# A transformer block: attention's first steps, product slots and the router's columns in another order

## The chip, the cores and the metric

The kernel runs on one core of a Trainium2 chip, as one launch. The metric is the device time of that core in microseconds (us); lower is better. All data are 32-bit floats.

## The reference

The reference is one block of a transformer over 256 positions of width 2048. It has six modulation vectors, a mixer of windowed attention and a gated MLP, and a layer of 16 experts of which each token takes two. Cut to what matters:

```python
mod = silu(c) @ w_ada + b_ada                     # 2048 x 12288
sh1, sc1, gt1, sh2, sc2, gt2 = split(mod, 6)
a = rms_norm(h, g_mix_pre) * (1 + sc1) + sh1
z = a @ w_in                                      # 2048 x 3584: q, k, v, u, v of the gated MLP
y = concat([rms_norm(window_attention(rope(q), rope(k), v, sink), g),
            rms_norm(spatial_gating(u, v), g)])
h = h + gt1 * rms_norm(y @ w_out, g_mix_post)     # w_out 2048 x 2048
f = rms_norm(h, g_ffn_pre) * (1 + sc2) + sh2
w = routing(f @ w_router)                         # one group of four, two experts in it
y = sum over 16 experts of w_e * (silu(f @ w_gate[e]) * (f @ w_up[e])) @ w_down[e]
h = h + gt2 * rms_norm(y, g_ffn_post)
```

## The kernel before

Every engine runs a stream of instructions that was written out by hand. Streams meet at semaphores only, and within an engine nothing overtakes anything, so an instruction that waits holds back all behind it.

**Weights** come as loads of 2 MB into a ring of six slots of SBUF. Slots 0 to 3 carry the modulation matrix: its columns are cut into twelve halves, n = 0 to 11, of 1024 columns, and half n comes as four loads, one to each of slots 0 to 3. Here a load is called (n, s). SyncE issues them in that order, each when its slot has been given back (`slot_free`). Slots 4 and 5 carry `w_in` and `w_out` in chunks of 512 columns, m = 3 to 10, each as two loads: (first half of the rows) in slot 4, (second half) in slot 5. GpSimd issues those. From m = 7 on it is `w_out` (`WIN` is 7, `WOUT` is 4). After the last chunk the same slots and the buffer `A` take the experts' weights, in the order of use, from SyncE's queue.

**VectorE** (`products(n, slots)`, line 779) multiplies the four row blocks of each slot by the column of silu(c) and adds them up, four instructions of 128x1024 a slot. The first instruction of the next slot gives the previous one back; the last instruction of a half gives slot 3 back. After slot 3 it adds the bias row, multiplies by the gain row where there is one, and signals `rows_ready`. The last half, n = 11, is done by TensorE. VectorE also does rope (lines 817 to 827), half of the copies out of PSUM around attention (`t_copy`), the row maxima and biases of the softmax (`scores`), the normalisation of the gated MLP (`norm_v`), its product (`gate`), and the residual.

**TensorE** turns each half into rows on all partitions (`widen(n)`, line 1271), which ScalarE copies away (`wide(n)`). Between these stand the projections: `project(m, half)` is 32 matmuls of 128x512 against one slot; `both(m)` is its two halves. Attention goes over two blocks of queries t: `q_tile(t)` transposes the queries, `scores(t)` forms the scores, `attend(t)` transposes the probabilities and multiplies with v. `y_tiles(part)` transposes the mixer's output for `w_out`. Transposed tiles alternate between two PSUM banks: with the numbers of `T_GROUPS`, VectorE copies the even ones and ScalarE the odd ones, and a bank is written again only when its copy is out.

**The router** needs the modulation halves 6 to 9. ScalarE sends their rows through three small DMAs into columns (lines 579 to 581) after `wide(9)`, then `wide(10)` follows. TensorE, after the last projection, transposes the blocks, runs `last_half`, transposes h, and routes. The first expert's matmuls start behind that.

Before, the order on TensorE around attention is `both(3)`, `widen(4)`, `q_tile(0)`, transposes of k, `scores(0)`, `both(4)`, `widen(5)`, `attend(0)`, `q_tile(1)`, `scores(1)`, `both(5)`, `attend(1)`, the mixing of the gated MLP, `widen(6)`, `project(6, 0)`, `y_tiles(0)`, `project(6, 1)`. VectorE has all of half 4 ahead of rope, and two slots of half 5 between rope and the copies of q and k.

## Time and profile before

| | us |
|---|---|
| median of 3 runs | 1417.43 |
| the three runs | 1414.04, 1417.43, 1417.60 |
| the profiled execution | 1414.41 |
| its span, first to last instruction | 1411.7 |
| TensorE busy | 1244.7 (88%) |
| VectorE busy | 397.5 (28%) |
| ScalarE busy | 179.7 (13%) |
| moved from HBM | 558.1 MB |

The page cuts the span into 40 slices of 35.3 us. The busy shares are an average over very unlike stages: the modulation and the first projections until about 165 us, attention and the other projections until 429 us, the router until 460 us, and sixteen experts after that. A timeline gives each group of like instructions its start, its length, and in brackets the idle time of the engine before it with what ended that. The profiled execution lies 3.0 us under the median of the three runs and within 0.4 us of the lowest of them.

### The profile page before, as it was taken

How to read it: one execution, taken by the hardware profiler on the slowest of the kernel's cores; microseconds unless marked ns; L12 is line 12 of the kernel's file. 1: busy time of each engine (PE TensorE's matmuls, PEld its weight loads, DVE VectorE, ACT ScalarE, POOL GpSimd, SP SyncE). 2: the span in 40 equal slices, each digit the busy share in tenths (PEclk: the TensorE clock that was granted, in tenths of full speed). 3: DMA queues.
4: the chain of work that ended last, by engine and by line, in shares of the span. 5: the costliest groups of instructions: out<-in, count | busy, mean ns of one | idle time of the engine just before them, and what ended most of it. 6: DMA issues, size and time to landing. Idle time of an engine off the chain costs nothing.

```text
span 1411.7 us, 12113 instructions
## 1 busy us (share of the span) xinstructions
PE 1244.7 (88%) x5128; PEld 524.9 (37%) x5128; DVE 397.5 (28%) x757; ACT 179.7 (13%) x323; POOL 29.4 (2%) x76
## 2 busy tenths in 40 slices
PE   4999699899998999998997888999779799877974
PEld 3444255544445436334432222533223263222321
DVE  5565777868837100020010020001002001000104
ACT  3102023311013102001100000200000030000001
POOL 1001000000001000000000000000000000000001
PEclk9999989999999999999999999999999999999997
DMA  9999974888998899999999999999999999999992
GB/s 384 427 426 381 411 293 199 362 353 363 427 426 361 342 400 428 425 428 429 428 426 429 429 426 429 429 425 428 429 426 429 429 426 427 429 428 426 428 422 85
DMA packets 40999, 561.04 MB, mean 397 GB/s; under 512 B 5040, under 2 KB 5056, under 8 KB 6640
## 3 DMA queue, kind: packets, MB, share of 16 engines
q1 hardware_dynamic: 37456, 523.29, 87.9%
q0 software_dynamic: 3040, 36.88, 6.4%
q8 instruction: 42, 0.69, 0.2%
q10 hardware_dynamic: 448, 0.08, 0.0%
q14 instruction: 13, 0.11, 0.0%
HBM read 558.10 MB, written 2.10 MB: 397 GB/s over the span
## 4 chain that ended last, share of the span: by engine, by line
PE 55%; DMA 38%; DVE 5%; issue 1%; ACT 1%; SPq 0%; DVEq 0%; ACTq 0%
DMA ring<-in_w_up 16%; PE ps L1535 16%; PE ps L1309 12%; PE ps L1560 11%; DMA ring<-in_w_ada 8%; DMA ring<-in_w_gate 8%; PE ps L1482 5%; PE ps L1509 3%; DMA ring<-in_w_down 2%; DMA A<-in_w_up 2%; PE ps L1259 2%; PE ps L1496 1%; DVE ring L793 1%; PE ps L1280 1%; DMA ring<-in_w_gmlp 1%
## 5 line engine op out<-in xcount | busy, mean ns | idle before, releaser
L1535 PE MATMUL ps<-ring,X 128*64 128x512 f32 x1760 | 394.6, 596 | 68.0 <-DMA ring<-in_w_up 36.5
L1535 PEld LDWEIGHTS ps<-ring,X 128*64 128x64 f32 x1760 | 120.6, 137 | 336.8 <-issue 214.0
L1148 DVE TENSOR_TENSOR mod_rows<-mod_rows,ps 128x512 f32<-128x512 f32 x16 | 11.0, 688 | 788.3 <-ACT mod_rows L635 788.3
L1560 PE MATMUL ps<-ring,bias_rows 128*64 128x512 f32 x880 | 197.5, 600 | 8.1 <-DMA ring<-in_w_down 5.7
L1309 PE MATMUL ps<-ring,T 128*128 128x512 f32 x256 | 111.7, 595 | 1.5 <-DMA ring<-in_w_gmlp 1.5
L1309 PE MATMUL ps<-ring,A 128*128 128x512 f32 x256 | 110.9, 592 | 1.0 <-DVE A L897 1.0
L1560 PEld LDWEIGHTS ps<-ring,bias_rows 128*64 128x64 f32 x880 | 61.1, 137 | 132.5 <-issue 116.8
L793 DVE SCALAR_TENSOR_TENSOR ring<-ring,vec_cols 128x1024 f32<-128x1024 f32 x77 | 98.9, 1285 | 2.8
L1259 PE MATMUL ps<-ring,T 128*128 128x512 f32 x192 | 87.2, 605 | 1.3 <-ACT T L465 1.3
L1535 PE MATMUL ps<-A,X 128*64 128x512 f32 x288 | 68.8, 622 | 14.2 <-DMA A<-in_w_gate 6.7
L1309 PEld LDWEIGHTS ps<-ring,T 128*128 128x128 f32 x256 | 48.7, 192 | 62.7 <-issue 59.7
L635 ACT ACTIVATE mod_rows<-ps 128x512 f32<-128x512 f32 x16 | 9.6, 598 | 487.8 <-PE ps L1535 487.8
L1309 PEld LDWEIGHTS ps<-ring,A 128*128 128x128 f32 x256 | 48.6, 190 | 62.0 <-issue 60.7
L1482 PE MATMUL ps<-gain_rows,Z 128*128 128x256 f32 (+1 forms) x256 | 65.7, 410 | 0.7 <-DVE gain_rows L1108 0.7
L1509 PE MATMUL ps<-Gt,bias_rows 128*128 128x512 f32 x128 | 63.5, 627 | 3.0 <-ACT Gt L648 2.3
L1482 PEld LDWEIGHTS ps<-gain_rows,Z 128*128 128x128 f32 x256 | 61.2, 328 | 10.5 <-issue 9.7
L648 ACT COPY Gt<-ps 64x1024 f32<-64x1024 f32 x32 | 32.2, 1008 | 257.1 <-PE ps L1560 256.9
L726 DVE SCALAR_TENSOR_TENSOR mod_rows<-ring,vec_cols,mod_rows 128x256 f32<-128x256 f32 x120 | 58.2, 485 | 4.3
L1259 PEld LDWEIGHTS ps<-ring,T 128*128 128x128 f32 x192 | 35.7, 192 | 44.0 <-issue 44.0
L1142 DVE TENSOR_TENSOR T<-T,ps 128x512 f32<-128x512 f32 x56 | 38.4, 686 | 32.1 <-PE ps L1509 31.9
L1535 PEld LDWEIGHTS ps<-A,X 128*64 128x64 f32 x288 | 20.4, 142 | 60.8 <-issue 36.9
L618 ACT ACTIVATE X<-ps,Z 128x256 f32<-128x256 f32 (+1 forms) x64 | 31.0, 534 | 92.9 <-PE ps L1482 92.9
(247 smaller groups left out, 649.6 us busy)
## 6 DMA issues: line engine op xcount, KB each, us to landing
ring<-in_w_gate SPq DMA_DIRECT2D x55, 2048.0 KB, 27.8
ring<-in_w_up SPq DMA_DIRECT2D x55, 2048.0 KB, 26.7
ring<-in_w_down SPq DMA_DIRECT2D x55, 2048.0 KB, 30.5
ring<-in_w_ada SPq DMA_DIRECT2D x48, 2048.0 KB, 16.2
A<-in_w_gate SPq DMA_DIRECT2D x9, 2048.0 KB, 29.3
A<-in_w_up SPq DMA_DIRECT2D x9, 2048.0 KB, 23.9
A<-in_w_down SPq DMA_DIRECT2D x9, 2048.0 KB, 30.5
ring<-in_w_gmlp POOLq DMA_DIRECT2D x8, 2048.0 KB, 14.9
```

Source lines behind the costliest of these rows:

```text
L618: ins = nc.scalar.activation(xT[:, k, 0:width], ps[:, banks[u], width * c:width * c + width], ACT.Identity, bias=mod_cols[:, 16 + k:17 + k ...
L648: ins = nc.scalar.copy(down_s[rows, (1 - r) if swapped else r, :], flat[rows, 2560:3584])
L726: ins = V.scalar_tensor_tensor(total, w, vec_cols[:, k:k + 1], total, ALU.mult, ALU.add)
L793: ch.link(V.scalar_tensor_tensor(own, w, vec_cols[:, k:k + 1], own, ALU.mult, ALU.add))
L1142: V.tensor_tensor(part, part, ps[:, 2 + n % 2, :], ALU.add).then_inc(summed, 1)
L1259: ins = M.matmul(ps[:, 2 * m + t, :], T[:, k, P * t:P * t + P], early_slot(s)[:, j, CH * m:CH * m + CH], start=(k == 0), stop=last)
L1280: ins = M.matmul(ada_wide[:, CH * cc:CH * cc + CH], ones[:], mod_rows[:, CH * cc:CH * cc + CH], start=True, stop=True)
L1309: ins = M.matmul(ps[:, bank + t, :], lhs[:, kk, P * t:P * t + P], chunk_slot(4 + half)[:, k, :], start=(kk == 0), stop=(kk == KC - 1))
L1482: ins = M.matmul(ps[:, banks[u], width * c:width * c + width], hv[:, t, d0:d0 + 509:4], pick[:, t, 0:width], start=(t == 0), stop=(t == TT ...
L1509: M.matmul(ps[:, 2 + n % 2, :], wpickT[:, h, P * t:P * t + P], down_s[:, h, cc:cc + CH], start=True, stop=True).then_inc(spread, 1)
L1535: ins = M.matmul(ps[64 * h:64 * h + 64, q % 2, :], xT[:, k, BLK * m:BLK * m + BLK], gate_up_slot(s)[:, j, CH * h:CH * h + CH], start=(k == ...
L1560: ins = M.matmul(ps[64 * r:64 * r + 64, 5 + cc, :], w, down_slot(s)[:, j, 1024 * h + CH * cc:1024 * h + CH * cc + CH], start=(k == 0), sto ...
```

## The change

On VectorE, rope moves ahead of the third slot of half 4; the copies of q stand between that slot and the fourth; of half 5 one slot instead of two stands ahead of the copy of k. The other slots of half 5 and the first of half 6 come directly behind `scores(0)`. `norm_v(3)` moves behind `scores(1)`. The last slot of half 6 comes after y is scaled; of halves 7 and 8, three slots (7, 0 to 2) stand before the second part of y, and (7, 3) and all of half 8 behind its copies. On TensorE, `q_tile(0)` stands between the two halves of projection 3, the transposes of k follow, and `widen(4)` comes after them; `widen(6)` moves behind `project(6, 0)`; `widen(10)` moves between the halves of the last projection. ScalarE follows: its q copy ahead of `z_chunk(3)`, `wide(6)` behind the squares of u, `wide(9)` and the three small DMAs one chunk earlier, `wide(10)` ahead of the last chunk's copies.

```diff
@@ ScalarE
+            for n in range(2):
+                t_copy("q0", n, qT[:, 4 * n:4 * n + 4, :])
             z_chunk(3)
             wide(4)
-            for n in range(2):
-                t_copy("q0", n, qT[:, 4 * n:4 * n + 4, :])
             t_copy("k", 0, kT)
...
-            wide(6)
...
             for t in range(TT):
                 square_u(5, t)
+            wide(6)
             for n in range(4):
                 yT_copy(n)
...
             for m in range(WOUT):
                 if m:
-                    wide(6 + m)
-                if m == 3:
+                    wide(6 + m if m < 3 else 10)
+                if m == 2:
+                    wide(9)
                     act.wait_ge(wide_out, 2 * SC2 + 2 - FIRST)
...
-                    wide(10)
@@ VectorE
-            products(4, range(4))
+            products(4, range(2))
...
-            products(5, range(2))
+            products(4, range(2, 3))
             for n in range(2):
                 t_copy("q0", n, qT[:, 4 * n:4 * n + 4, :])
+            products(4, range(3, 4))
+            products(5, range(1))
             t_copy("k", 0, kT)
...
             scores(0)
+            products(5, range(1, 4))
+            products(6, range(1))
             dve.wait_ge(late_in, 6 * 16)
...
-            norm_v(3)
-            products(5, range(2, 4))
-            products(6, range(1))
             probs_out(0)
             for n in range(2):
                 t_copy("q1", n, qT[:, 4 * n:4 * n + 4, :])
             scores(1)
+            norm_v(3)
             norm_v(4)
-            products(6, range(1, 4))
+            products(6, range(1, 3))
             probs_out(1)
...
             ins.then_inc(y_ready, 1)
+            products(6, range(3, 4))
             gate(5)
-            products(7, range(3))
+            products(7, range(1))
             for n in range(4):
                 yT_copy(n)
-            products(7, range(3, 4))
-            products(8, range(1))
+            products(7, range(1, 3))
             gate(6)
...
             for n in range(4, 8):
                 yT_copy(n)
-            products(8, range(1, 4))
+            products(7, range(3, 4))
+            products(8, range(4))
@@ TensorE
-            both(3)
-            widen(4)
...
+            project(3, 0)
             q_tile(0)
+            project(3, 1)
             transposes("k", 0, [zv[:, t, O_K + HD * k:O_K + HD * k + HD] for k in range(KV) for t in range(TT)])
+            widen(4)
             scores(0)
...
-            widen(6)
...
             project(6, 0)
+            widen(6)
             y_tiles(0)
...
             project(WIN + 2, 1)
+            project(WIN + 3, 0)
             widen(10)
-            both(WIN + 3)
+            project(WIN + 3, 1)
             pe.sem_inc(slot_free[5], 1)
 
+            pe.wait_ge(z_out, 2 * (WIN + WOUT - 1))
             pe.wait_ge(mod_in, 3 * 16)
```

**The start of attention, TensorE.** Before, from projection 3 (L1309) over `widen(4)` (L1280) and the twelve transposes of q and k (L1286) to the scores (L1338, L1339):

```order
L1309 MATMUL ps<-ring,T 128x512 x32
L1280 MATMUL ps<-mod_rows,ones 128x512 x2
L1286 MATMUL ps<-ident,Z 128x128 x12
L1338 MATMUL ps<-A 128x256
L1339 MATMUL ps<-mask,ident 128x128
```

With the change (the lines are 3 higher):

```order
L1312 MATMUL ps<-ring,T 128x512 x16
L1289 MATMUL ps<-ident,Z 128x128 x8
L1312 MATMUL ps<-ring,T 128x512 x16
L1289 MATMUL ps<-ident,Z 128x128 x4
L1283 MATMUL ps<-mod_rows,ones 128x512 x2
L1338 MATMUL ps<-A 128x256
L1339 MATMUL ps<-mask,ident 128x128
```

The eight transposes of q now stand inside the projection, and the rows of half 4 are widened behind the transposes of k.

**The same place, VectorE.** Before, from the end of rope (L826) on; L787, L789 and L793 are product slots, L771 the copies out of PSUM, L841 to L844 the softmax's maxima and biases, L869 the start of `norm_v(3)`:

```order
L826 TENSOR_TENSOR Z<-A 128x10x16
L787 TENSOR_SCALAR ring<-ring,vec_cols 128x1024
L793 SCALAR_TENSOR_TENSOR ring<-ring,vec_cols 128x1024 x3
L789 SCALAR_TENSOR_TENSOR ring<-ring,vec_cols 128x1024
L793 SCALAR_TENSOR_TENSOR ring<-ring,vec_cols 128x1024 x3
L771 COPY A<-ps 128x512 x4
L841 TENSOR_REDUCE stats<-A 128x8
L842 SCALAR_TENSOR_TENSOR stats<-stats,sink_b 128x8
L843 TENSOR_TENSOR stats<-sink_b,stats 128x8
L844 TENSOR_SCALAR stats<-stats 128x8
L869 BN_STATS bn<-Z 128x6 x4
```

With the change:

```order
L826 TENSOR_TENSOR Z<-A 128x10x16
L789 SCALAR_TENSOR_TENSOR ring<-ring,vec_cols 128x1024
L793 SCALAR_TENSOR_TENSOR ring<-ring,vec_cols 128x1024 x3
L771 COPY A<-ps 128x512
L789 SCALAR_TENSOR_TENSOR ring<-ring,vec_cols 128x1024
L793 SCALAR_TENSOR_TENSOR ring<-ring,vec_cols 128x1024 x2
L797 SCALAR_TENSOR_TENSOR mod_rows<-ring,vec_cols 128x1024
L803 TENSOR_TENSOR mod_rows<-mod_rows,bias_rows 128x1024
L807 TENSOR_TENSOR mod_rows<-mod_rows,gain_rows 128x1024
L787 TENSOR_SCALAR ring<-ring,vec_cols 128x1024
L793 SCALAR_TENSOR_TENSOR ring<-ring,vec_cols 128x1024 x3
L771 COPY A<-ps 128x512 x3
```

The second half of half 4 is now behind rope, with the copy of q in it, and one slot of half 5 (L787) is what is left ahead of the copy of k (the first of the x3; the other two are score tiles).

**Around the mixing of the gated MLP, TensorE.** Before, from the mixing (L1385) over `widen(6)` to `project(6, 0)` and the transposes of y:

```order
L1385 MATMUL ps<-Z,X 128x128 x16
L1280 MATMUL ps<-mod_rows,ones 128x512 x2
L1309 MATMUL ps<-ring,T 128x512 x16
L1286 MATMUL ps<-ident,Z 128x128 x16
L1309 MATMUL ps<-ring,T 128x512 x16
```

With the change:

```order
L1388 MATMUL ps<-Z,X 128x128 x16
L1312 MATMUL ps<-ring,T 128x512 x16
L1283 MATMUL ps<-mod_rows,ones 128x512 x2
L1289 MATMUL ps<-ident,Z 128x128 x16
L1312 MATMUL ps<-ring,T 128x512 x16
```

`widen(6)` stands behind the first half of projection 6 instead of ahead of it.

## Rows read from the trace of the kernel before

**Rows 1.** The page's 40 slices of 35.3 us: granted TensorE clock, HBM traffic.

```profile
PEclk9999989999999999999999999999999999999997
GB/s 384 427 426 381 411 293 199 362 353 363 427 426 361 342 400 428 425 428 429 428 426 429 429 426 429 429 425 428 429 426 429 429 426 427 429 428 426 428 422 85
```

**Rows 2.** Timeline of TensorE, first attention block (start, us, engine, line, idle before).

```profile
149.25 14.00 PE L1309 MATMUL ps<-ring,T 128*128 128x512 f32 x32 [1.54 <-DMA ring<-in_w_gmlp]
163.09 1.88 PE L1280 MATMUL ps<-mod_rows,ones 128*128 128x512 f32 x4
...
177.32 1.11 PE L1286 MATMUL ps<-ident,Z 128*128 128x128 f32 x4 [11.48 <-DVE A L771]
179.22 1.22 PE L1338 MATMUL ps<-A 128*128 128x256 f32 x2 [0.78 <-DVE A L771]
...
187.06 27.63 PE L1309 MATMUL ps<-ring,T 128*128 128x512 f32 x64
```

**Rows 3.** Timeline of VectorE, 144 to 205 us.

```profile
144.41 1.28 DVE L789 SCALAR_TENSOR_TENSOR ring<-ring,vec_cols 128x1024 f32<-128x1024 f32 x1 [9.64 <-DMA ring<-in_w_ada]
...
160.08 0.32 DVE L821 TENSOR_TENSOR A<-Z,angle 128x160 f32<-128x160 f32 x1
...
163.40 0.75 DVE L787 TENSOR_SCALAR ring<-ring,vec_cols 128x1024 f32<-128x1024 f32 x1
...
190.67 0.87 DVE L869 BATCH_NORM_STATS2 bn<-Z 128x6 f32<-128x128 f32 x4
...
199.44 1.28 DVE L789 SCALAR_TENSOR_TENSOR ring<-ring,vec_cols 128x1024 f32<-128x1024 f32 x1
...
204.72 1.28 DVE L789 SCALAR_TENSOR_TENSOR ring<-ring,vec_cols 128x1024 f32<-128x1024 f32 x1
```

**Rows 4.** Load (5, 0): its issue on SyncE, and its time to landing.

```profile
L307 SPq DMA_DIRECT2D ring<-in_w_ada x1: 920/920/920, 135.4 to 135.4; - x1
...
DMA to landing us min/median/max: 27.0/27.0/27.0
```

**Rows 5.** Chunk 4, first half: its issue on GpSimd, and its time to landing.

```profile
L388 POOL DMA_DIRECT2D ring<-in_w_gmlp x1: 537/537/537, 148.0 to 148.0; - x1
...
DMA to landing us min/median/max: 25.6/25.6/25.6
```

**Rows 6.** Timeline of TensorE, 225 to 290 us.

```profile
225.22 0.70 PE L1338 MATMUL ps<-A 128*128 128x256 f32 x2 [1.04 <-DVE A L771]
...
230.56 27.63 PE L1309 MATMUL ps<-ring,T 128*128 128x512 f32 x64
...
261.10 1.16 PE L1356 MATMUL ps<-Z,A 128*128 128x128 f32 x8
...
264.55 3.74 PE L1385 MATMUL ps<-Z,X 128*128 128x128 f32 x32
272.43 3.09 PE L1280 MATMUL ps<-mod_rows,ones 128*128 128x512 f32 x4 [4.14 <-issue]
...
289.65 1.04 PE L1286 MATMUL ps<-ident,Z 128*128 128x128 f32 x8
```

**Rows 7.** Timeline of VectorE, 260 to 422 us.

```profile
260.36 0.69 DVE L771 COPY A<-ps 128x512 f32<-128x512 f32 x1
...
271.93 1.29 DVE L890 TENSOR_TENSOR Z<-Z 128x512 f32<-128x512 f32 x2
...
368.32 1.28 DVE L797 SCALAR_TENSOR_TENSOR mod_rows<-ring,vec_cols 128x1024 f32<-128x1024 f32 x1 [4.71 <-PE ps L1280]
...
421.05 0.48 DVE L954 MEMSET X<- 128x512 f32 x1 [21.22 <-DMA Z<-X]
```

**Rows 8.** Timeline of TensorE, the last projection.

```profile
399.66 1.96 PE L1280 MATMUL ps<-mod_rows,ones 128*128 128x512 f32 x4 [2.26 <-ACT X L479]
...
429.01 0.64 PE L1418 MATMUL ps<-ident,Z 8*128 8x8 f32 x4
```

**Rows 9.** The page's DMA issues (KB each, median us to landing): chunks of w_out.

```profile
ring<-in_w_out POOLq DMA_DIRECT2D x8, 2048.0 KB, 14.0
```

## The prediction

> **What bounds the kernel now.** I read the page's slices first [rows 1]. From slice 16 to slice 39 the HBM traffic stands at 422 to 429 GB/s: the experts' stage is bound by transfers, and no change in order makes those bytes fewer. Their end is the moment at which that stream starts, plus its bytes. So the question is when the stream starts, and before slice 16 the traffic is not full: slices 6 and 7 (176 to 247 us) carry 293 and 199 GB/s. Against 428, slices 4 to 15 fall short by 47, 17, 135, 229, 66, 75, 65, 1, 2, 67, 86 and 28 GB/s, 818 in all, and 818 / 428 x 35.3 = 67 us of transport unused. The transfers therefore wait for slots there, and the slots wait for the engines.
>
> Of the engines I read TensorE's timeline next. From 187 to 429 us it is nearly gapless: projections of 27.5 us each (187.06 to the next start at 214.53, two halves of 13.75) with attention between them. Its gaps are the places to gain: 11.48 and 0.78 us before k's transposes and the scores [rows 2], 4.14 us before `widen(6)` [rows 6], 2.26 us before `widen(10)` [rows 8]. The first gap ends on a VectorE copy, L771: VectorE was busy with two slots of half 5 and reached q's copy at 176.6. After the gaps the matmuls ran slower: the scores took 187.06 - 179.22 = 7.84 us against 230.56 - 225.22 = 5.34 for the second block [rows 2, 6]. Behind 429 us the router and the first expert hang on TensorE's own order, so an earlier end of the last projection moves the whole rest.
>
> **The change, part by part.** I walk both engines with the durations of the trace and ask at each step which of them is late. One product slot is 204.72 - 199.44 = 5.28 us of VectorE [rows 3]; a half of a projection is 13.75 us; a `widen` 1.7.
>
> *Start of attention.* VectorE waited 9.64 us for load (4, 2), until 144.41 [rows 3]. Rope, 163.40 - 160.08 = 3.3 us, goes into that wait and costs nothing. So q is ready when `project(3, 0)` ends at 147.7 (the 1.54 us wait of [rows 2] begins there), and the eight transposes, 1.0 us, fill TensorE's wait for the chunk: no cost. `project(3, 1)` ends at 163.1 as before. Half 4 still ends at 160.1, since its loads set that, with q's copy (0.7) in the gap between two loads. Next on VectorE is slot (5, 0): issued at 135.4, landed 27.0 later, at 162.4 [rows 4]. It ends at 167.1, then the copy of k, 0.7, and the scores start at 168.0 instead of 179.2. TensorE meanwhile does k's transposes and `widen(4)` (163.1 to 165.3) and waits 2.7 us. The scores take 5.3 at full clock, until 173.3. The first half of chunk 4 was issued at 148.0 and lands at 173.6 [rows 5], so `both(4)` starts at 173.6 instead of 187.06: **13.5 us** sooner.
>
> *To the end of attention.* Softmax values: VectorE was done with its part 190.67 - 187.06 = 3.6 us after the scores, now at 177.0. Three slots of half 5 with two row instructions (15.8 + 2.5) and one slot of half 6 (4.7) end at 200. TensorE needs the rows of half 5 at 173.6 + 27.5 = 201.1. From `widen(5)` to the end of `scores(1)` TensorE took 16.0 us (214.53, which is 187.06 + 27.47, to 230.56) [rows 2, 6], so `both(5)` runs from 217.1 to 244.6. VectorE is at 220.7 behind `scores(1)` and now has both `norm_v` there, 2 x (199.44 - 190.67) = 17.5 [rows 3], then two slots, 10.6: 248.8. TensorE is in `attend(1)` from 244.6 and needs a VectorE copy, which comes at 249.2. **Here the change adds a wait**: in the trace that copy started at 260.36 and the multiplication behind it at 261.10, 3.45 us before the end of `attend(1)` at 264.55 [rows 6, 7]; now 249.2 + 0.74 + 3.45 = 253.4. Lead: 264.55 - 253.4 = 11.1 us, so 2.4 are given back.
>
> *Mixing and projection 6.* Before: 25.1 us from 264.55 to 289.65, with the wait of 4.14 (the profile names no engine; in the code it is `mixed_out` from ScalarE) and a `widen(6)` and a half projection that took 289.65 - 272.43 = 17.2 instead of 15.4, slowed by 1.8 [rows 6]. Now 3.6 + 13.75 + 1.7 = 19.1, if the rows of half 6 are there in time. VectorE reached `gate(5)` 271.93 - 264.55 = 7.4 us after `attend(1)` [rows 6, 7], so 260.8; slot (6, 3) and its bias end at 267.3; TensorE asks at 270.8: 3.5 us to spare. Lead: 17.1.
>
> *y and the rest.* ScalarE now copies `wide(6)` (1.0) ahead of y's first tile, which costs TensorE 0.6. Lead: 16.5. From here TensorE's order is unchanged until `widen(10)`, where 2.26 us of waiting for ScalarE's copy of half 9 disappear [rows 8]; `wide(9)` now stands ahead of chunk 9's copies. Lead: **18.8 us**; the last projection ends at 410.2 instead of 429.0.
>
> *Does VectorE keep up?* It gained less than TensorE. Walked on, half 7 is ready at 313.4 (asked for at 320.7), half 8 at 336.6 (350.0), half 9 at 361.1 (365.5), half 10 at 384 to 389 (394.7). Before, VectorE even waited 4.71 us for TensorE [rows 7]; that slack pays for this. *Do the loads?* A 2 MB load is 4.9 us at 428 GB/s. From 303 to 381 us the walk asks for some 17, 82 us of transport in 78, so loads of half 10 come 2 to 5 us late, inside the 5 to 10 us to spare. A chunk of `w_out` lands 14.0 us after its issue [rows 9] and has 13.75 + 1.7 = 15.5: still in time, by little. The three small DMAs go out some 33 us sooner. Before, VectorE waited 21.2 us for them and had them at 421.05, when TensorE was still in the last projection until 429.01 [rows 7, 8]; now they can take 40 us without holding anyone, and ScalarE's 2.5 us of issuing falls where it waits for a chunk. Gain and cost: 0. Without that earlier issue they would have become late: 421.05 is past the new end at 410.2. The load of x for the residual, behind the last chunk on GpSimd's queue, may come a little after the last chunk's first tile; `last_half` on TensorE covers that.
>
> Sum: 13.5 - 2.4 + 6.0 - 0.6 + 2.3 = 18.8 us.
>
> **The clock.** The granted clock is 0.8 of full in slice 6, which holds the scores that follow the wait of 11.48 us [rows 1, 2]; they took 7.84 us instead of 5.34. After 4.14 us of waiting `widen(6)` took 3.09 instead of 1.88, after 2.26 us `widen(10)` took 1.96, nearly full [rows 2, 6, 8]. The new wait before the scores is 2.7 us, closest to the last, and I take no loss. The bounds are 0 and 4.0 us: 2.5 for slow scores, less 0.3 in which chunk 4 was not there anyway, and the 1.8 that `widen` and a projection lost at 272. The Trainium skill, TensorE: Matmul & The Clock Gate, section "What's actually happening", says that the throttled state is the default and that activity releases it; by that rule a wait in a thin stretch could leave 1.2 GHz in force and the start of attention would keep some of its slowness.
>
> **Rivals.**
> (a) *The clock falls at the new wait.* Both prices above, 2.2 + 1.8 = 4.0 us: 14.8 saved. For it: rows show a fall after 4.14. Against: none after 2.26.
> (b) *VectorE becomes the bound.* TensorE has 4.4 us to spare at `widen(9)`, 3.5 at `widen(6)`. If loads come later than walked and VectorE waits for two whole loads more, 9.8 - 4.4 = 5.4 us of the lead go, and half a load (2.4) for one chunk that comes late: 11.0 saved. For it: the loads are asked for faster than they can come from 303 us on.
> (c) *The lead is not passed on.* The experts' stream would have to start no sooner; then nothing changes. For it: the stream is full for 24 slices [rows 1]. Against: slices 13 and 14 carry 361 and 342 GB/s, so at the end of this stretch transfers still wait for TensorE.
> (d) *Slower.* The copy of k stands behind slot (5, 0), whose load is in a crowded queue. Each us by which it lands later than 162.4 moves the scores by one. It decides from 18.8 + 4.2 = 23 us on, a landing after 185.4, 50 us from its issue instead of 27.0 [rows 4]. A landing at 190 would give 27.6 - 18.8 = 8.8 us more. Nothing ahead of that load in the queues has moved, so little speaks for it.
>
> **How the numbers follow.** The profiled execution took 1414.4 with a span of 1411.7; 18.8 less is 1395.6. The runs lie at 1414.0 and at 1417.4 and 1417.6; the four executions together have a mean of 1415.9, and from that I subtract: 1397.1. Chances: the walk as it stands 0.57, 1397.1 (1393 to 1400); (a) 0.17, 1401.1; (b) 0.14, 1404.9; (c) 0.07, 1415.9; (d) 0.05, 1424.7. The range goes from 1391.0 (the lowest execution less 18.8, and 4 for gaps that close further) to 1406.0. About 0.3%, 4.2 us, is what a measurement of this kernel can tell from no change. Faster by more than that: 0.57 + 0.17 + 0.14 = 0.88; within it 0.07; slower 0.05.
>
> **What would show it.** In the profile of the changed kernel: the wait before k's copy gone and scores starting near 168; `both(4)` near 173.6; a wait of 2 to 3 us inside `attend(1)` on VectorE's L771; no wait before `widen(6)` and `widen(10)`; the end of the last projection near 410; the first expert matmul near 441 instead of 459.6; full traffic from there. Scores of over 7 us would show (a); a wait of TensorE for rows, or on chunks, between 320 and 400 us shows (b). I am wrong if traffic in slices 13 to 15 is full and the end does not move.

## The result and the profile after

| | before | after |
|---|---|---|
| median of 5 runs, us | 1416.20 | 1396.80 |
| lowest and highest, us | 1414.04, 1417.60 | 1396.12, 1402.32 |
| profiled execution, us | 1414.41 | 1396.61 |
| its span, us | 1411.7 | 1394.0 |
| mean granted TensorE clock | 0.981 | 0.990 |

The ratio of the times is 0.9876, with a 95% interval of 0.9865 to 0.9887: 1.2% faster. Of 1415 us that is 17.5, with an interval of 16.0 to 19.1. The two medians of the table lie 19.4 apart, outside that interval, and the profiled spans 17.7; so 17.5 is the saving that is used below. The forecast was 1397.1 us, with a range of 1391.0 to 1406.0.

The page's 40 slices of the changed kernel, each 34.9 us (the rows of before are [rows 1]):

```profile
PEclk9999999999999999999999999999999999999998
GB/s 384 427 428 374 411 427 162 323 280 423 427 423 427 414 416 428 428 428 428 428 427 428 428 428 427 427 427 428 428 428 427 429 427 428 428 427 428 428 424 89
```

The holes of slices 13 and 14 (361 and 342 GB/s before, 427 and 414 now) are gone, and so is that of slice 10. The hole of attention, now slices 7 to 9, stays: transfers still wait there for slots. The 8 of slice 6 in the clock row is gone as well; the last slice had a 7 and has an 8.

The timeline of TensorE around the first block of attention (start, us, engine, line, idle before; answers to [rows 2]):

```profile
149.44 14.00 PE L1312 MATMUL ps<-ring,T 128*128 128x512 f32 x32 [0.36 <-DMA ring<-in_w_gmlp]
163.28 0.60 PE L1289 MATMUL ps<-ident,Z 128*128 128x128 f32 x4
163.72 1.88 PE L1283 MATMUL ps<-mod_rows,ones 128*128 128x512 f32 x4
168.66 0.70 PE L1338 MATMUL ps<-A 128*128 128x256 f32 x2 [3.06 <-DVE A L771]
...
170.86 1.06 PE L1338 MATMUL ps<-A 128*128 128x256 f32 x2
...
175.67 27.63 PE L1312 MATMUL ps<-ring,T 128*128 128x512 f32 x64
```

The wait of 11.48 us is gone. In its place stands one of 3.06, on the copy of k, and behind it the scores take 175.67 - 168.66 = 7.0 us. The row at 170.86 shows why: two score matmuls take 1.06 us, against 0.60 to 0.70 at full clock. The granted clock over 165 to 175.67 us is 0.84. So the clock did fall to its lower level (1.2 GHz) at the new wait, which the prediction held to be less likely than not.

The timeline of VectorE over the same place (answers to [rows 3]):

```profile
144.60 1.28 DVE L789 SCALAR_TENSOR_TENSOR ring<-ring,vec_cols 128x1024 f32<-128x1024 f32 x1 [6.02 <-DMA ring<-in_w_ada]
...
163.17 0.75 DVE L787 TENSOR_SCALAR ring<-ring,vec_cols 128x1024 f32<-128x1024 f32 x1 [2.88 <-DMA ring<-in_w_ada]
163.96 3.92 DVE L793 SCALAR_TENSOR_TENSOR ring<-ring,vec_cols 128x1024 f32<-128x1024 f32 x3
167.92 0.69 DVE L771 COPY A<-ps 128x512 f32<-128x512 f32 x1
```

VectorE waits 2.88 us for load (5, 0), then does the slot, then copies k: the order that the walk had, 0.8 us later. Load (5, 0) and the first half of chunk 4 took 27.3 and 25.9 us to land, against 27.0 and 25.6 in [rows 4, 5]. These are the answers of the trace for the two loads, the first issued by SyncE at 135.9 and the second by GpSimd:

```profile
DMA to landing us min/median/max: 27.3/27.3/27.3
...
L388 POOL DMA_DIRECT2D ring<-in_w_gmlp x1: 537/537/537, 148.5 to 148.5; - x1
...
DMA to landing us min/median/max: 25.9/25.9/25.9
```

TensorE from the end of attention to the first expert (answers to [rows 6, 8]):

```profile
251.70 1.16 PE L1356 MATMUL ps<-Z,A 128*128 128x128 f32 x8 [2.51 <-DVE A L771]
...
255.14 3.74 PE L1388 MATMUL ps<-Z,X 128*128 128x128 f32 x32
258.71 13.90 PE L1312 MATMUL ps<-ring,T 128*128 128x512 f32 x32
272.45 1.88 PE L1283 MATMUL ps<-mod_rows,ones 128*128 128x512 f32 x4
274.17 1.04 PE L1289 MATMUL ps<-ident,Z 128*128 128x128 f32 x8
...
290.84 13.90 PE L1312 MATMUL ps<-ring,A 128*128 128x512 f32 x32
...
395.86 1.88 PE L1283 MATMUL ps<-mod_rows,ones 128*128 128x512 f32 x4
...
411.40 0.64 PE L1423 MATMUL ps<-ident,Z 8*128 8x8 f32 x4
...
423.30 2.05 PE L1445 MATMUL ps<-ident,Z 128*128 128x128 f32 x16 [1.92 <-DVE A L982]
...
429.82 0.40 PE L1458 MATMUL ps<-Z,mod_rows 128*128 128x20 f32 x2 [2.26 <-DVE mod_rows L978]
...
443.49 7.09 PE L1540 MATMUL ps<-ring,X 128*64 128x512 f32 x32
```

No wait stands ahead of `widen(6)` (272.45) or `widen(10)` (395.86). The wait of 2.51 us in `attend(1)` is new, and so is that of 1.92 in the router; the router's other one, 2.26, was 1.54 before. The last row is the first expert's matmul, at 459.60 before.

VectorE in the last stretch (answers to [rows 7]):

```profile
366.66 0.75 DVE L787 TENSOR_SCALAR ring<-ring,vec_cols 128x1024 f32<-128x1024 f32 x1 [3.15 <-DMA ring<-in_w_ada]
...
372.22 1.28 DVE L789 SCALAR_TENSOR_TENSOR ring<-ring,vec_cols 128x1024 f32<-128x1024 f32 x1 [0.84 <-DMA ring<-in_w_ada]
...
381.47 1.28 DVE L789 SCALAR_TENSOR_TENSOR ring<-ring,vec_cols 128x1024 f32<-128x1024 f32 x1 [4.00 <-DMA ring<-in_w_ada]
...
393.29 1.23 DVE L807 TENSOR_TENSOR mod_rows<-mod_rows,gain_rows 128x1024 f32<-128x1024 f32 x1
...
397.76 0.48 DVE L957 MEMSET X<- 128x512 f32 x1
...
411.51 0.69 DVE L943 TENSOR_TENSOR T<-T,Gt 128x512 f32<-128x512 f32 x1 [11.48 <-DMA Z<-in_x]
```

Where VectorE waited for TensorE before, it now waits three times for loads of half 10 (for loads of half 9 it waits 0.56 and 0.90). Their rows are ready at 393.29 + 1.23 = 394.5, and TensorE asks for them at 395.86: 1.3 us to spare. The router's columns are there when VectorE comes to them (397.76, no wait), where it had waited 21.2 us. But the load of x now holds it for 11.48 us. The transport is full by then; TensorE's busy time, the other engines', the granted clock, the DMA share and the traffic from 310 us to `widen(10)` are:

```profile
310.00:395.86 85.86, 85.86 (x202) 38.00 (x200) 74.50 (x62) 10.02 (x21) 4.86 (x14) 1.00 1.00 422
```

The chain of waits of the changed kernel has that load on it:

```profile
382.30 0.28 issue
382.59 0.52 POOL ring L388
383.11 28.38 DMA Z<-in_x
```

A chunk of `w_out` lands 14.1 us after its issue in the median, as before [rows 9].

| lead over before, us | predicted | measured |
|---|---|---|
| start of `both(4)` | 13.5 | 187.06 - 175.67 = 11.4 |
| end of `attend(1)` | 11.1 | 264.55 - 255.14 = 9.4 |
| first transposes of y | 17.1 | 289.65 - 274.17 = 15.5 |
| start of `project(7, 0)` | 16.5 | 305.95 - 290.84 = 15.1 |
| end of the last projection | 18.8 | 429.01 - 411.40 = 17.6 |
| first expert matmul | about 18.6 | 459.60 - 443.49 = 16.1 |
| span | 18.8 | 1411.7 - 1394.0 = 17.7 |

### The profile page after: what moved, and what is told of

It is laid out like the page before. It is cut to its first block, busy times and chain, and to the rows that moved or that the text cites. A ratio compares the mean times of both kernels' runs of the same rounds, so it can differ in the third digit from the quotient of the medians.

```text
span 1394.0 us, 12112 instructions
## 1 busy us (share of the span) xinstructions
PE 1235.2 (89%) x5128; PEld 520.9 (37%) x5128; DVE 397.2 (28%) x757; ACT 179.9 (13%) x323; POOL 31.1 (2%) x76
## 4 chain that ended last, share of the span: by engine, by line
PE 52%; DMA 40%; DVE 6%; ACT 1%; issue 1%; SPq 0%; DVEq 0%; POOL 0%; ACTq 0%
DMA ring<-in_w_up 16%; PE ps L1540 16%; PE ps L1565 11%; PE ps L1312 10%; DMA ring<-in_w_gate 8%; DMA ring<-in_w_ada 8%; PE ps L1487 5%; PE ps L1514 3%; DMA ring<-in_w_down 2%; DMA A<-in_w_up 2%; DMA Z<-in_x 2%; PE ps L1262 2%; PE ps L1501 1%; DVE ring L793 1%; DMA ring<-in_w_gmlp 1%
## 5 line engine op out<-in xcount | busy, mean ns | idle before, releaser
L1540 PE MATMUL ps<-ring,X 128*64 128x512 f32 x1760 | 394.5, 596 | 71.3 <-DMA ring<-in_w_up 37.6
L793 DVE SCALAR_TENSOR_TENSOR ring<-ring,vec_cols 128x1024 f32<-128x1024 f32 x77 | 98.9, 1285 | 2.8
L1540 PE MATMUL ps<-A,X 128*64 128x512 f32 x288 | 65.5, 596 | 13.6 <-DMA A<-in_w_gate 7.5
L648 ACT COPY Gt<-ps 64x1024 f32<-64x1024 f32 x32 | 32.2, 1007 | 257.6 <-PE ps L1565 257.4
## 6 DMA issues: line engine op xcount, KB each, us to landing
ring<-in_w_down SPq DMA_DIRECT2D x55, 2048.0 KB, 30.5
A<-in_w_gate SPq DMA_DIRECT2D x9, 2048.0 KB, 30.5
A<-in_w_down SPq DMA_DIRECT2D x9, 2048.0 KB, 30.5
```

What stands on the lines that cost most here:

```text
L648: ins = nc.scalar.copy(down_s[rows, (1 - r) if swapped else r, :], flat[rows, 2560:3584])
L793: ch.link(V.scalar_tensor_tensor(own, w, vec_cols[:, k:k + 1], own, ALU.mult, ALU.add))
L1540: ins = M.matmul(ps[64 * h:64 * h + 64, q % 2, :], xT[:, k, BLK * m:BLK * m + BLK], gate_up_slot(s)[:, j, CH * h:CH * h + CH], start=(k == ...
```

## Experiments

The first four expectations come from the prediction's walk, and what each calls theory 1 is not the same: for the start of attention alone it is that VectorE holds the lead back, with the additive sum as the rival; for the others it is that each part is worth its own term. After those four a second explanation took its place, called theory 2 in the later ones: once the middle part is in, the rows of half 10 come later than TensorE asks for them, and the new place of `widen(10)` is the cover for that. The parts are **A** (start of attention, up to the first slot of half 6 behind `scores(0)`), **B** (the middle: `widen(6)`, `wide(6)`, the slots (6, 3) to (8, 3)) and **C** (the end: `widen(10)` between the halves of the last projection, the columns and `wide(9)` one chunk sooner). Each time stands beside runs of the kernel before on the same chip, so the ratios compare, not the times. The last column is read from one profiled execution of each kernel; that of A with B took 1409.51 us, 3.6 under its median.

| kernel | median, us | before beside it | ratio, 95% interval | first expert matmul |
|---|---|---|---|---|
| A | 1415.45 | 1414.93 | 1.0005 [0.9996, 1.0014] | 459.18 |
| B | 1419.21 | 1414.93 | 1.0037 [1.0023, 1.0051] | 465.56 |
| C | 1412.03 | 1414.93 | 0.9982 [0.9973, 0.9991] | 456.98 |
| A, B | 1413.10 | 1414.93 | 0.9986 [0.9977, 0.9996] | 455.87 |
| A, C | 1410.66 | 1414.88 | 0.9966 [0.9953, 0.9979] | 457.55 |
| B, C | 1408.77 | 1414.88 | 0.9957 [0.9945, 0.9969] | 455.22 |
| A, B, C (the change) | 1396.80 | 1416.20 | 0.9876 [0.9865, 0.9887] | 443.49 |

By the ratios (of 1415 us, each good to 1.3 to 2 us) they save singly -0.7, -5.2 and 2.5 us, 3.4 less than nothing; together 17.5. Taken from the whole, A is worth 11.5 us (0.9957 against 0.9876), B 12.7 (0.9966) and C 15.6 (0.9986).

These are the times of the same profiled executions at which the rows of half 10 are ready and TensorE asks for them, for the kernels with `widen(10)` in its old place:

| kernel | rows ready, us | asked for, us |
|---|---|---|
| before | 395.2 | 397.4 |
| A | 393.6 | 395.8 |
| B | 404.5 | 392.2 |
| A, B | 394.6 | 382.5 |

So B makes these rows 9.3 us later only where A is missing. With A in, B makes them 1.0 us later, but brings TensorE there 13.3 us sooner. So where this text calls the rows of the whole late, it is against the moment at which TensorE would ask for them: at 394.5 they come no later than before, they have only not followed TensorE.

**Part A alone.** To the kernel before, only the start of attention:

```diff
@@ TensorE
-            both(3)
-            widen(4)
+            project(3, 0)
             q_tile(0)
+            project(3, 1)
@@ VectorE
-            products(4, range(4))
-            products(5, range(2))
+            products(4, range(2))
...
-            norm_v(3)
...
             scores(1)
+            norm_v(3)
```

> The kernel before with only the start of attention changed: rope, q's copies and k's transposes early, slots of half 5 behind scores(0), norm_v(3) behind scores(1); widen(6), halves 7 and 8 and the router's columns stay as before. Theory 1 (VectorE limits the lead): both(4) starts some 11 us sooner, but VectorE now has both norm_v and all three slots of half 6 ahead of the copy that attend(1) needs, about 257.6, so attend(1) ends only 3 us sooner than before and the kernel gains 2 to 4 us (1412 to 1414). Rival (the parts add up, each gap is worth itself): the 11 us are carried to the end, less 2.4: about 1407.

Measured 1415.45: nothing, and both expected times missed. The wait that theory 1 named is there, with the copy at 257.2 where it had 257.6, but less of the lead is left behind it than the 3 us expected. TensorE's timeline of this kernel shows `both(4)` started at 175.45, 11.6 us sooner, and then:

```profile
257.90 2.08 PE L1355 MATMUL ps<-Z,A 128*128 128x128 f32 x8 [8.93 <-DVE A L771]
...
262.95 3.74 PE L1387 MATMUL ps<-Z,X 128*128 128x128 f32 x32
270.83 2.62 PE L1282 MATMUL ps<-mod_rows,ones 128*128 128x512 f32 x4 [4.14 <-issue]
```

`attend(1)` waits 8.93 us for a VectorE copy. Slot (6, 3) still stands ahead of that copy here (5.28 us), and both `norm_v` do; of the lead 1.6 us are left at 262.95. Part B takes the slot away, and the wait is 2.51. The last 1.6 us go behind `widen(10)`, which waits 2.26 as before but then runs at the lower clock (3.55 us instead of 1.96).

**Part B alone.** To the kernel before, the middle:

```diff
-            products(6, range(1, 4))
+            products(6, range(1, 3))
...
+            products(6, range(3, 4))
             gate(5)
-            products(7, range(3))
+            products(7, range(1))
...
-            products(7, range(3, 4))
-            products(8, range(1))
+            products(7, range(1, 3))
...
-            products(8, range(1, 4))
+            products(7, range(3, 4))
+            products(8, range(4))
```

> The kernel before with only the middle changed: slot (6, 3) behind the scaling of y, widen(6) behind project(6, 0), wide(6) behind the squares, halves 7 and 8 placed as in the changed kernel. Theory 1: the wait of 4.14 us before widen(6) and the slow matmuls behind it (1.8) go, ScalarE's wide(6) costs 0.6: 5 to 6 us less, about 1411. Rival (additive only in appearance: this part is the cover for the first, worth nothing by itself because VectorE reaches y later): 0 to 2 us less.

Measured 1419.21, slower than before, which neither expectation had. The middle itself goes as meant, `widen(6)` has no wait; at the end TensorE's timeline has:

```profile
404.53 3.40 PE L1281 MATMUL ps<-mod_rows,ones 128*128 128x512 f32 x4 [12.32 <-DVE mod_rows L807]
```

That wait can be put together from rows. TensorE asks for half 10 at 404.53 - 12.32 = 392.2, before at 399.66 - 2.26 = 397.4: 5.2 sooner. The rows are ready at 403.25 + 1.23 = 404.5, before at 395.2: 9.3 later. Before, they had 397.4 - 395.2 = 2.2 to spare. 5.2 + 9.3 - 2.2 = 12.3. The rows are late since VectorE waits for loads in this stretch (3.18, 1.32 and 3.92 us for those of half 10). Why the loads are late is argued from rows: the slots of halves 7 and 8 are given back later. The same stretch in part B alone and in the kernel before (the last number is the traffic in GB/s):

```profile
264.00:310.00 46.00, 45.03 (x148) 23.36 (x147) 33.47 (x56) 12.89 (x35) 1.06 (x2) 1.00 0.77 297
```

```profile
264.00:310.00 46.00, 41.36 (x133) 21.27 (x132) 35.91 (x53) 12.89 (x35) 1.06 (x2) 0.96 0.89 354
```

57 GB/s over 46 us are 2.6 MB behind, more than one load. At 428 GB/s that is 6 us of the 9.3; the rest was not looked into.

**Part C alone.** To the kernel before, the last part:

```diff
@@ ScalarE
-                    wide(6 + m)
-                if m == 3:
+                    wide(6 + m if m < 3 else 10)
+                if m == 2:
+                    wide(9)
@@ TensorE
+            project(WIN + 3, 0)
             widen(10)
-            both(WIN + 3)
+            project(WIN + 3, 1)
```

> The kernel before with only the router's columns one chunk sooner and widen(10) between the halves of the last projection. Theory 1: the wait of 2.26 us before widen(10) goes and the last projection ends 2.3 us sooner, but the load of x for the residual lands as late as before, so about 1.5 us arrive at the end: 1414 to 1415. Rival (the load sets the router): the time does not change at all, within 0.5 us.

Measured 1412.03, more of a gain than either expectation had (1414 to 1415, or none). By the ratio the part is worth 2.5 us: the prediction's term of 2.3, in a kernel where the rows aren't late.

**Parts A and B.** The changed kernel with the last part undone:

> The changed kernel without its last part: the router's columns and widen(10) as before. Theory 1 (TensorE's order still sets the end): 2.3 us slower than the changed kernel, about 1399, since the wait before widen(10) is back. Rival (from 305 us on the transfers are gapless in the changed kernel, so that stretch is bound by them): the same as the changed kernel, 1396.8, within 1 us, with the last projection ending 2.3 us later but the x load landing at the same time. Start of attention and middle together should be worth 16 to 19 us, against about 9 for the two run singly.

Measured 1413.10; what stood in the expectation missed this by 14 us and more. TensorE's timeline:

```profile
394.67 3.68 PE L1283 MATMUL ps<-mod_rows,ones 128*128 128x512 f32 x4 [12.16 <-DVE mod_rows L807]
```

The rows of half 10 are ready at 393.38 + 1.23 = 394.6, to 0.1 us as in the changed kernel. `widen(10)` asks at 382.5 in its old place, so it waits 12.16 us, and itself takes 1.8 longer at the lower clock. This was the finding that changed the explanation: part C is no gain of 2.3 us on top of the others, it is the cover for rows that come later than TensorE now asks.

**Which half of part C.** The changed kernel with only the columns and `wide(9)` as before (`widen_late`), and with only `widen(10)` as before (`columns_soon`):

```diff
@@ widen_late, ScalarE
-                    wide(6 + m if m < 3 else 10)
-                if m == 2:
-                    wide(9)
+                    wide(6 + m)
+                if m == 3:
@@ columns_soon, TensorE
-            project(WIN + 3, 0)
             widen(10)
-            project(WIN + 3, 1)
+            both(WIN + 3)
```

> The changed kernel, but wide(9) and the three small DMAs for the router's columns stay one chunk later, as before; only widen(10) has moved between the halves of the last projection. Theory 2 (half 10's rows, ready near 394.5 because its loads come late, set TensorE at widen(10); moving that by one half projection of 13.7 us is what lets the lead through): within 1.5 us of the changed kernel, 1396 to 1399, with the columns landing near 408, before the last projection ends at 411. Rival (the columns, the part named in the change, carry it): near the kernel without the whole part, 1409 to 1413.

> The changed kernel, but widen(10) stands ahead of the whole last projection, as before; the columns go off one chunk sooner. Theory 2: TensorE waits 12 us for the rows of half 10 again, and the kernel is as slow as the one without the whole part, 1410 to 1413. Rival (columns): near the changed kernel, 1397 to 1399.

`widen_late`: 1399.61, ratio 0.9888 [0.9873, 0.9903], 0.6 us above what theory 2 expected and 9 below its rival. `columns_soon`: 1412.10, as theory 2 expected, ratio 0.9980 [0.9969, 0.9990], with this row in TensorE's timeline:

```profile
396.93 3.78 PE L1283 MATMUL ps<-mod_rows,ones 128*128 128x512 f32 x4 [12.67 <-DVE mod_rows L807]
```

So it is the place of `widen(10)` that carries part C. The columns sent off sooner, which the change is partly named after, are worth at most a little: the ratios differ by 0.0012, 1.7 us, and their intervals overlap. In the profiled executions the first expert of `widen_late` comes 2.5 us later, but 1.2 of these are there at the mixing (256.32 against 255.14), ahead of anything that this edit touches: the clock fell at the wait of 2.50 us in `attend(1)`, and the next group took 2.07 us instead of 1.16. In `widen_late` the columns land at 409.81, ahead of the last projection's end at 412.58; the prediction's fear that they would be late without the earlier issue doesn't come true.

**Parts B and C, parts A and C.** These were meant to test the new explanation on kernels that it had not been made from.

> The kernel before with the middle part and the last part of the change, without the start of attention. Theory: the middle part alone lost because widen(10) stood 12.3 us for half 10's rows and about 1.5 us more ran at the slower clock; behind the first half of the last projection it has that cover, so the first expert matmul comes at about 451.8 and the time is 1403 to 1406. Rival (the parts' prices add): +4.3 and -2.9 us, about 1416.

> The kernel before with the start of attention and the last part of the change, without the middle part. Theory: the wait of about 9 us in attend(1) that the start of attention left stays, since slot (6, 3) and the copy of y still stand ahead of its operand; only the 2.26 us wait at widen(10) and about 1.7 us of slower clock go: 1411 to 1412. Rival: the start's 11 us now come through: about 1403.

B with C: 1408.77. `widen(10)` has no wait (406.62, rows ready at 405.3), so adding the two prices, 1416, is ruled out by 7 us. The expected 1403 to 1406 was missed too, by 3: the first expert comes at 455.22, not 451.8. Of these 3.4 us, 2.8 are in the router, which takes 455.22 - 422.16 = 33.1 us here and 465.56 - 435.33 = 30.2 in part B alone. VectorE's row says what it waits for:

```profile
422.48 0.69 DVE L941 TENSOR_TENSOR T<-T,Gt 128x512 f32<-128x512 f32 x1 [11.63 <-DMA Z<-in_x]
```

Against the whole, without A both the rows of half 10 (405.3 against 394.5) and the end of the last projection (422.16 against 411.40) come 10.8 us later: A moves the two together.

A with C: 1410.66, 0.3 us under what was expected (1411 to 1412). The wait in `attend(1)` is 8.92 us, that at `widen(10)` is gone. This prices B in the whole: 8.92 - 2.51 = 6.4 us of that wait, and from the mixing to `project(7, 0)` 306.41 - 265.01 = 41.4 us here against 290.84 - 255.14 = 35.7, so 5.7. That makes 12.1 of the 12.7.

**The copy of k first.** The changed kernel with k's copy ahead of slot (5, 0) and slot (6, 1) ahead of `probs_out(0)`:

```diff
-            products(5, range(1))
             t_copy("k", 0, kT)
+            products(5, range(1))
...
-            products(6, range(1))
+            products(6, range(2))
...
-            products(6, range(1, 3))
+            products(6, range(2, 3))
```

> The changed kernel with VectorE's copy of k ahead of slot (5, 0), and slot (6, 1) behind (6, 0), ahead of the first probabilities instead of behind norm_v(4). Theory 2: the wait of 3.06 us before the scores and the slow scores go, both(4) starts with the landing of chunk 4 near 174.4 instead of 175.7; the wait of 2.5 us in attend(1) goes; with that TensorE, VectorE and the loads all come 2 to 4 us sooner until 305, and the end too: 1393 to 1395. Rival (the loads of half 10 or the expert stream do not shift): widen(10) waits, and the time stays at 1396 to 1397.

Measured 1398.20, ratio 0.9879 [0.9864, 0.9895]: the same as the change (0.9876), 3 us and more off the expectation. The waits of 3.06 and 2.51 us are gone; in the scores one of 0.48 is left, and two larger ones are new (TensorE's timeline):

```profile
175.05 29.43 PE L1312 MATMUL ps<-ring,T 128*128 128x512 f32 x64 [3.15 <-DMA ring<-in_w_gmlp]
...
210.38 1.16 PE L1356 MATMUL ps<-Z,A 128*128 128x128 f32 x8 [1.00 <-DVE A L771]
```

The scores are done at 171.9 and TensorE waits for chunk 4, whose landing is 0.6 us ahead of where the scores end in the changed kernel. And the clock falls at this wait just as it did at the other: 29.43 us for the two halves instead of 27.63.

**The small loads later.** Chunk 4's first half takes 25.9 us to land and `w_out`'s chunks 14.1. Ahead of it on GpSimd's queue stand five small loads (`gain_v`, the spatial weights, the router's weights and biases, 1.2 MB). The changed kernel with these behind both halves of chunk 4:

> The changed kernel with the five small GpSimd loads (gain_v, w_spatial, the routers' biases and w_router, 1.2 MB together) issued behind both loads of chunk 4 instead of ahead of them. Chunk 4's first half lands 3 to 5 us sooner, at about 170; but scores(0) ends at 175.7, so both(4) starts there as before: at most 1 us less, 1396 to 1397. Rival (the landing of chunk 4 at 174.4 also sets the start): 1.5 us or more less, under 1395.

Measured 1400.97, ratio 0.9894 [0.9880, 0.9909]. The chunk lands 15.9 us after its issue:

```profile
L388 POOL DMA_DIRECT2D ring<-in_w_gmlp x1: 531/531/531, 148.3 to 148.3; - x1
...
DMA to landing us min/median/max: 15.9/15.9/15.9
```

That is 10 us sooner, twice what was expected, and worth nothing, as in this kernel it isn't waited for. If anything it is slower than the change (0.9876, the intervals just touch). The profiled execution is 5.5 us longer than that of the change, and its TensorE timeline shows where:

```profile
169.62 1.22 PE L1338 MATMUL ps<-A 128*128 128x256 f32 x2 [3.91 <-DVE A L771]
...
177.74 27.63 PE L1312 MATMUL ps<-ring,T 128*128 128x512 f32 x64
...
253.77 2.04 PE L1356 MATMUL ps<-Z,A 128*128 128x128 f32 x8 [2.51 <-DVE A L771]
...
258.63 3.62 PE L1388 MATMUL ps<-Z,X 128*128 128x128 f32 x31
```

Load (5, 0) comes 0.9 us later, the scores take 8.1 us, and the wait in `attend(1)` is again 2.51, but this time the clock falls at it. 2.1 us are lost by 177.74 and 3.5 by 258.63.

**The load of x.** The changed kernel with this load issued by SyncE ahead of load (11, 2) instead of by GpSimd behind the last chunk:

```diff
+                    if n == HALVES - 1 and s == 2:
+                        sp.wait_ge(t_done, T_AT["yT", 7] + 1)
+                        sp.dma_start(hv, x_d).then_inc(x2_in, 16)
...
-                    pool.dma_start(hv, x_d).then_inc(x2_in, 16)
```

> The changed kernel with the 2 MB load of x for the residual issued by SyncE ahead of load (11, 2) instead of by GpSimd behind the last chunk. Theory 2 (the stretch from 305 us on is bound by transfers, which are gapless): x lands 5 to 10 us sooner, TensorE's waits of 1.9 and 2.3 us in the router shrink and the first expert starts 1.5 to 4 us sooner, but the same bytes are owed, so the end moves by less than 1 us: 1396 to 1397. Rival (TensorE's order sets the end there): all of it arrives, 1393 to 1395.

Measured 1395.72, ratio 0.9866 [0.9851, 0.9881]. The load is issued at 387.1, 4 us later than in the changed kernel, and takes 19.4 us, so it lands 5 us sooner:

```profile
406.49 0.69 DVE L943 TENSOR_TENSOR T<-T,Gt 128x512 f32<-128x512 f32 x1 [7.42 <-DMA Z<-in_x]
```

From the end of the last projection to the first expert it is 441.38 - 410.59 = 30.8 us, in the kernel before 30.6 and in the changed kernel 443.49 - 411.40 = 32.1. So the load of x costs the changed kernel 1.3 to 1.5 us. The first expert comes 2.1 us sooner than there; the other 0.8 are no work of this edit. They are there at the end of the last projection already, and come from the scores, which ran at full clock in this execution:

```profile
168.95 0.70 PE L1338 MATMUL ps<-A 128*128 128x256 f32 x2 [3.09 <-DVE A L771]
...
174.75 27.73 PE L1312 MATMUL ps<-ring,T 128*128 128x512 f32 x64 [0.29 <-DMA ring<-in_w_gmlp]
```

The wait ahead of them is as long as in the changed kernel (3.06), and the granted clock from 165 to 174.5 us is 1.00 where it was 0.84. TensorE then waits for chunk 4, so 174.75 is where `both(4)` starts at full clock.

Measured, the whole lies between the two expectations (1396 to 1397, and 1393 to 1395). The two ratios' intervals overlap; that the whole is faster than the change is likely, not shown. The Trainium skill (DMA: Bandwidth & Descriptors, "Issuing engines are not separate DMA queues") says that transfers run on the same 16 engines and interleave whichever engine issued them, and that issuing from several engines saves only issuing time. By that rule the issuing engine alone would not move the landing. In these runs the landing time did change, from 28.4 to 19.4 us, with the queue and with the place among the loads; which of the two did it wasn't tried.

**All three.** The small loads later, k's copy first and the load of x by SyncE, together, as a candidate for the best:

> The changed kernel with three edits at once: the small loads behind chunk 4, the k copy ahead of slot (5, 0) with slot (6, 1) ahead of probs_out(0), and the x load of the router issued by SyncE ahead of load (11, 2). Theory: both(4) starts at about 172 instead of 175.7, attend(1) doesn't wait, the x load lands sooner: 1391 to 1394. Rival: the 1.3 us that half 10's rows have to spare at widen(10) are the cap, a wait shows there, and the time is 1395 to 1396.

Measured 1396.35, ratio 0.9866 [0.9851, 0.9880]: no better than the load of x alone. `both(4)` starts at 171.45, 4.2 us ahead of the changed kernel, with one wait of 0.53 us in the scores and no slow one. TensorE's and VectorE's timelines show where it goes:

```profile
209.72 2.08 PE L1356 MATMUL ps<-Z,A 128*128 128x128 f32 x8 [5.74 <-DVE A L771]
...
256.28 3.74 PE L1388 MATMUL ps<-Z,X 128*128 128x128 f32 x32
```

```profile
195.38 0.75 DVE L787 TENSOR_SCALAR ring<-ring,vec_cols 128x1024 f32<-128x1024 f32 x1 [2.01 <-DMA ring<-in_w_ada]
...
203.25 1.28 DVE L789 SCALAR_TENSOR_TENSOR ring<-ring,vec_cols 128x1024 f32<-128x1024 f32 x1 [3.16 <-DMA ring<-in_w_ada]
```

Slot (6, 1), put ahead of `probs_out(0)`, waits for its load, and `attend(0)` waits 5.74 us behind it. By 256.28 the kernel is 1.1 us behind the changed one. The rival named half 10's rows as the cap. It had the number about right (1395 to 1396) and the place wrong: `widen(10)` doesn't wait.

## Why the prediction was right, and where it was not

The time came 0.3 us from the forecast. That it is so near is in part luck: by the ratio 17.5 us were saved and by the spans 17.7, where the sum had 18.8. Several terms were wrong in size, and one line of cover failed; they are small or cancel in the sum. (The lower end of the range, by its own working, is 1391.2 and not 1391.0.)

**Start of attention (13.5, measured 11.4).** The order of events came as walked: rope and the transposes of q at no cost, k's copy behind slot (5, 0), the wait gone. The term was too large by 2.1. The scores took 7.0 us, not 5.3, but not all of these 1.7 count: with full clock at the same wait (the kernel with the load of x moved) `both(4)` starts at 174.75, held by chunk 4. So 0.9 of the 2.1 are rival (a)'s price, of which only this part came true, and 1.2 are the chunk, which the walk had at 173.6. `widen(6)` ran at 1.88, full clock. The rival had been put at 0.17; the fall at the first of its two places did happen, here and in six of the other seven kernels that wait there.

**`attend(1)` (-2.4, measured -2.0).** The new wait came where the walk had it, on the line that it named, 2.51 us long. Part A without part B shows what it rests on: with slot (6, 3) in its old place the wait is 8.93.

**Mixing and `widen(6)` (+6.0, measured +6.1), `wide(6)` (-0.6, measured -0.4).** As walked.

**`widen(10)` (+2.3, measured +2.5): the right size for the wrong reason, and the step that failed.** The walk had half 10's rows ready at 384 to 389, with 5 to 10 us to spare. They were ready at 394.5, with 1.3. It allowed for loads 2 to 5 us late; VectorE waited 3.15 + 0.84 + 4.00 = 8.0 us for loads of half 10 alone. The term was therefore mis-sized as a term: undone, this edit costs not 2.3 us but about 16 (0.9986 against 0.9876). The prediction would have given a kernel without it 1399; it runs at 1413. What made the number good is that the move of `widen(10)` by 13.75 us covers a lateness of 12.2. Rival (b), VectorE as the bound, was that close. The seven kernels that hold part B and ran `widen(10)` behind the half projection had rows ready 1.2 to 1.7 us before they were asked for, whatever their lead. So rows and TensorE seem to hang on the same earlier moment; that is read from the traces, not tested by itself.

**"`last_half` covers that" (0, measured -1.5).** The load of x lands at 411.5, 28.4 us after its issue, 24.9 before the change. VectorE stands 11.48 us for it and starts on the last chunk 0.1 us behind the end of the last projection (411.51 against 411.40), where before it started 5.5 ahead (423.55 against 429.01). TensorE then has waits of 1.92 and 2.26 us in the router, of which 1.54 were there before. The load issued by SyncE gives 1.3 us of it back.

**The end (0, measured +1.6).** From the first expert's matmul to the end it is 952.1 us before and 950.5 after. In all fourteen kernels this stretch lies between 950.4 and 952.6. So rival (c) is out: the experts' stage starts sooner and ends sooner by as much, and the time is the start of that stage plus 951 or so. The 1.6 us were not looked into.

Rival (d) needed load (5, 0) to take 50 us; it took 27.3.

## What to carry to other kernels

When three reorderings shorten one chain, price each against the wait that comes last without it, not against the wait that it removes: here the three singly gave 3.4 us less than nothing and together 17.5. A step that seems worth little may be the cover of the others, so ask of each what it would cost to leave it out, and for that work out when each operand is ready, transfers included, once the transport is full.

## What was not expected of the hardware

- The same wait of 2.51 us, at the same place in the program, was followed by full clock in one kernel (the next group 1.16 us) and by the lower level in another (2.04). Eight kernels wait 2.56 to 3.91 us ahead of the first scores. In seven of them the scores were slow (7.0 to 8.1 us instead of 5.3), even after the shortest wait; in one, after 3.09 us, they ran at full clock. A wait of 2.26 us was followed by 1.96 us in the kernel before and by 3.55 in part A alone. So how long TensorE stands is not enough to say whether the clock falls. The Trainium skill (TensorE: Matmul & The Clock Gate, "What's actually happening") says that recent activity decides, and that one kernel can show other numbers of slow matmuls from run to run; these rows, which are from different kernels, fit that, though no run here varied the activity ahead of a fixed wait.
- 1.2 MB of small loads ahead of a 2 MB load, issued by the same engine, made its landing 25.9 us instead of 15.9. At 428 GB/s these bytes alone would be 2.8 us.
- In one execution of the changed kernel a load of 2 MB took 9.0 us to land for the quickest chunk of `w_out`, 14.1 for these chunks in the median, 28.4 for the load of x and 30.5 in the median for the experts' `w_down`, by the place where it was issued.
